# Routing of the next token tile interleaved with the marks and dots of the current one, in a sparse expert layer

## The chip, the cores and the metric

The kernel runs on one NeuronCore of a Trainium2 chip. Its engines are TensorE (PE; PEld is its weight loading), VectorE (DVE), ScalarE (ACT), GpSimd (POOL) and SyncE (SP), which issues DMAs. ACT and POOL issue DMAs too. The metric is the time of one execution in microseconds on the device, lower is better. Three timed runs of the kernel before gave 1714.51 to 1722.57 us, median 1716.66.

## The reference

A transformer block over 512 tokens of width 1024, in float32: four kinds of attention with gates, a layer norm, then an expert layer (PEER) and a second norm. The change is in the expert layer:

```
q = x @ wq                                  # 8 heads, 2 x 64
sub = q . subkeys                           # t, 8 heads, 2 halves, 128 keys
s_top, i_top = top_k(sub, 16)               # per token, head, half
cand = s_top[0][:, None] + s_top[1][None]   # 16 x 16 sums
sc, ci = top_k(cand, 16)
eid = i1 * 128 + i2                         # 8 x 16 experts of 16384
gate = softmax(sc)
h = gelu(x . u[eid]);  out = sum(gate * h * v[eid])
```

## The kernel before

The expert layer treats the four tiles of 128 tokens in two ways. For tile 0, the rows of `u` and `v` that each token chose are fetched by indirect DMA: fetch e brings 128 rows, one for each token (`get_u`, L512, 512 KB), and DVE takes 128 dot products with the tokens in one instruction (`dot`, L1126, a "dot" below; 128 in all). For tiles 1 to 3 (384 tokens) all 16384 experts are computed densely: 128 units of `u`, each a 512 KB load by SP (`load_unit`, L363), split into a high half by ACT (`split_hi`, L560) and a low half by POOL (`expert_lo`, L503), and multiplied by PE in 24 matmuls of 384 columns (L1362 to L1364). ACT applies gelu to a unit's result (L751) and stores it to DRAM. What a token does not choose is later multiplied by a gate of zero.

The gates of tiles 1 to 3 are therefore spread over all experts. DVE routes a tile (`route`, L1141): five passes over `sub` for the two top-8 rounds (`max`, `max_index`, `match_replace`, `max`, `max_index`, 16 instructions each), the candidates' sums, five passes over these, then index arithmetic in which one-hot tiles are written to PSUM (`hot`, L1208 to L1214), and the softmax; `pick_set` tells PE. PE transposes the picks (`turn_picks`, L1721), DVE copies them (`spread_picks`, L1233). Then, for each group of eight tokens, DVE builds 16-bit one-hot tiles (`mark`: `match` L1252, `left` L1253, two `right` L1256), and PE multiplies them into two banks of gates (`gates_of`, 16 matmuls, L1733). There are 16 groups for a tile, 48 in all. ACT copies the banks to `stage` (`take_gates`, L766), and after every four groups stores 2 MB to DRAM.

PE, ACT, DVE, POOL and SP each run their own in-order list, written out by unit number. The order around the change, before:

- units 0 to 15: DVE routes tile 0. Then for tiles b = 1, 2, 3: 14 units in which DVE routes tile b with 3 or 6 dots between its steps, then 16 units with one group of marks each and 30 dots spread over them (`dots_by`). Thus marks lie beside units 30 to 45, 60 to 75 and 90 to 105. From unit 106 (`TAIL`) on, the remaining dots are made beside the last 22 units.
- PE, in the marked units: unit k, then the gates of group k, which wait for DVE's `right_set`. Before the first of a tile: `turn_picks`, which waits for `pick_set`.
- ACT, in unit j: `split_hi(j+3)`, then the gelu of j. The gates of unit k's group are taken before unit k+1; those of a tile's last group after the gelu of the unit that follows.
- POOL, step k: `expert_lo(k)`, the low half for unit k+2, then `rows_to(dots_by(k-1) + 5)`: fetches into five slots; a fetch into a slot waits until the dot that used it is done. From unit 30 on.
- SP: the loads of the units in order. After load P-8 (unit 120) it waits until all 48 groups are taken and stored, and issues `load_gates(0, 0)`, 1.5 MB of gates that come back from DRAM; after load P-4 `load_gates(0, 1)`.

After unit 127 comes the value phase: 128 units of `v` on PE, each with its gates times gelus made by DVE (`times_gelu`, L1270), beside the fetched rows of `v` for tile 0. Its first unit needs the gate loads and all 128 dots, since DVE makes them first.

Of the kernel before, what the change touches and what calls it, by code (L numbers as in the profile page):

```python
# [21 lines left out]
F16 = mybir.dt.float16  # L22
# [3 lines left out]
P = 128  # L26
S = 512
NT = S // P
# [8 lines left out]
EH, EK = 8, 16  # L37
# [28 lines left out]
N_QUAD = DT // 4  # L66
MARKED = 8
# [3 lines left out]
FIRST_UNITS, ROUTE_UNITS, MARK_UNITS = 16, 14, 16  # L71
TAIL = FIRST_UNITS + 3 * (ROUTE_UNITS + MARK_UNITS)
ROUTE_DOTS, MARK_DOTS = (3, 6, 6), 30
U_SLOTS, V_SLOTS = 5, 6
# [5 lines left out]
def routed_at(j):  # L80

    return FIRST_UNITS + (j - 1) * (ROUTE_UNITS + MARK_UNITS)


def dots_before(b):

    return sum(ROUTE_DOTS[:b]) + MARK_DOTS * b


def dots_by(k):  # L90

    if k < FIRST_UNITS:
        return 0
    b, at = divmod(k - FIRST_UNITS, ROUTE_UNITS + MARK_UNITS)
    if k >= TAIL:
        return min(P, dots_before(3) + (P - dots_before(3)) * (k - TAIL + 1) // (P - TAIL - 4))
    if at < ROUTE_UNITS:
        return dots_before(b) + ROUTE_DOTS[b] * max(0, at - 6) // (ROUTE_UNITS - 7)
    return dots_before(b) + ROUTE_DOTS[b] + MARK_DOTS * (at - ROUTE_UNITS + 1) // MARK_UNITS
# [73 lines left out]
def peer_block(nc, xT, x_rows, w_units, u_units, v_rows, u_rows, sinks, ln1_g, ln1_b, subk, ln2_g, ln2_b,  # L173
# [3 lines left out]
    def at(name, kb, shape, dt=F32):  # L177
        return nc.alloc_sbuf_tensor_at(name, shape, dt, offset=base + int(kb * 1024))
# [65 lines left out]
    s_top = at("s_top", R + 8, [P, EH, 2, EK])  # L244
# [12 lines left out]
    right = [at(f"right{i}", R + kb, [P, 3, MARKED // 2, P, 2], F16) for i, kb in enumerate((22, 2))]  # L257
# [96 lines left out]
    with nc.Block() as block:  # L354
# [3 lines left out]
        def _(sp):  # L358
# [86 lines left out]
        def _(pool):  # L445
# [105 lines left out]
        def _(act):  # L551
# [203 lines left out]
            def expert_unit(j):  # L755

                split_hi(U_EXP + j + HI_AHEAD)
                gelu_of(j)
# [18 lines left out]
            def gate_exp(b):  # L777
                act.wait_ge(gexp_in, b + 1)
                act.activation(pick[:, 2, :], pick[:, 2, :], ACT.Exp).then_inc(gexp_done, 1)

            for k in range(FIRST_UNITS):
                expert_unit(k)
                if k == FIRST_UNITS - 4:
                    gate_exp(0)
            for b in range(1, NT):
                for k in range(ROUTE_UNITS):
                    expert_unit(routed_at(b) + k)
                    if k == 0 and b > 1:
                        take_gates(32 * (b - 1) - 2)
                        take_gates(32 * (b - 1) - 1)  # L790
                    if k == ROUTE_UNITS - 3:
                        gate_exp(b)
                for k in range(MARK_UNITS):
                    j, q = routed_at(b) + ROUTE_UNITS + k, 32 * (b - 1) + 2 * k
                    if k > 0:
                        take_gates(q - 2)
                        take_gates(q - 1)
                    expert_unit(j)
# [12 lines left out]

            for j in range(TAIL, P):
                expert_unit(j)
                if j == TAIL:
                    take_gates(N_QUAD - 2)
                    take_gates(N_QUAD - 1)
                if j >= P - 3:
                    gh_high(j - (P - 3))
# [15 lines left out]
        def _(dve):  # L834
# [306 lines left out]
            def route(b, dots_here=lambda: None):  # L1141
# [8 lines left out]
                for h, p in halves:  # L1150
                    ins = dve.max_index(i_top[:, h, p, 0:8], s_top[:, h, p, 0:8], work[:, h, p, :])
                settled(ins)
                for h, p in halves:
                    ins = dve.match_replace(work[:, h, p, :], s_top[:, h, p, 0:8], work[:, h, p, :], TAKEN)
                settled(ins)
                for h, p in halves:
                    ins = dve.max(s_top[:, h, p, 8:16], work[:, h, p, :])
                settled(ins)
                for h, p in halves:
                    ins = dve.max_index(i_top[:, h, p, 8:16], s_top[:, h, p, 8:16], work[:, h, p, :])  # L1160
                settled(ins)

                if b > 1:
                    dve.wait_ge(gate_full, 32 * (b - 1))
# [7 lines left out]
                dots_here()  # L1172
# [3 lines left out]
                settled(ins)  # L1176
                for h in range(EH):
                    ins = dve.max_index(c_pos[:, h, 0:8], c_top[:, h, 0:8], rows[:, h, :])
                settled(ins)
                for h in range(EH):  # L1180
                    ins = dve.match_replace(rows[:, h, :], c_top[:, h, 0:8], rows[:, h, :], TAKEN)
                settled(ins)
                for h in range(EH):
                    ins = dve.max(c_top[:, h, 8:16], rows[:, h, :])
# [6 lines left out]
                settled(ins)  # L1191
                pos = c_pos[:].rearrange("p h k -> p (h k)")
# [129 lines left out]
            dve.wait_ge(own_x, 1)  # L1322
            for b in range(1, NT):
# [3 lines left out]
                for k in range(MARK_UNITS):  # L1327
                    mark(P // MARKED * (b - 1) + k)
                    dots_to(dots_by(routed_at(b) + ROUTE_UNITS + k))
# [29 lines left out]
        def _(pe):  # L1359
# [380 lines left out]
            for b in range(1, NT):  # L1740
                for k in range(ROUTE_UNITS):
                    expert_unit(routed_at(b) + k)
                turn_picks(b)
                for k in range(MARK_UNITS):
                    expert_unit(routed_at(b) + ROUTE_UNITS + k)
                    for quad in (2 * k, 2 * k + 1):
                        gates_of(32 * (b - 1) + quad)
# [84 lines left out]
```

## Time and profile before

| | |
|---|---|
| median of 3 timed runs | 1716.66 us |
| profiled execution | 1707.7 us, of which the span is 1705.9 |
| busy share of the span | PE 97%, PEld 85%, DVE 73%, ACT 41%, POOL 49% |
| units 30 to 127 (from the first `turn_picks` to the value phase) | 664.8 to 1174.1 us |

Times in rows are in us from the span's start. A busy PE is not PE at its peak: matmuls are pipelined. PEclk is the mean granted TensorE clock, 1.00 being 2.4 GHz.

### The profile page before, as it was taken

The numbers are of one execution on the slowest core, as the hardware profiler recorded it, in microseconds if no ns is written. First come the engines' busy times: TensorE is split into PE (matmuls) and PEld (weight loads), VectorE is DVE, ScalarE is ACT, GpSimd is POOL, SyncE is SP. The second block draws the span as 40 slices with busy tenths as digits, with TensorE's granted clock in tenths as the row PEclk, the third lists the DMA queues.
The fourth block names the chain that finished last, engine by engine and source line by source line (L and its number), as shares of the span: only waits on it lengthen the run. The fifth ranks groups of instructions, "written<-read, shape, count | busy, mean of one in ns | idle before, by whom it ended". The sixth has DMA issues, their size and how long they took to land.

```text
span 1705.9 us, 24150 instructions
## 1 busy us (share of the span) xinstructions
PE 1651.9 (97%) x9013; PEld 1449.1 (85%) x9013; DVE 1251.1 (73%) x2462; ACT 691.9 (41%) x1030; POOL 831.9 (49%) x492
## 2 busy tenths in 40 slices
PE   9999999999999998899989989999999999999997
PEld 7778777788899998899989988999888888888886
DVE  3586894421255795999999999535888888888886
ACT  4545545422324344343443434333433333333332
POOL 6332233344633676776876677785524223332312
PEclk9999999999999999999999999999999999999999
DMA  5121122242422566997899689997999999999952
GB/s 203 63 75 62 50 75 74 87 148 87 161 74 71 177 208 236 343 379 233 291 379 364 222 290 367 375 372 284 394 401 354 375 382 358 375 376 353 385 200 86
DMA packets 126499, 417.61 MB, mean 245 GB/s; under 512 B 12976, under 2 KB 32432, under 8 KB 124848
## 3 DMA queue, kind: packets, MB, share of 16 engines
q1 hardware_dynamic: 70320, 232.81, 38.2%
q0 software_dynamic: 36864, 134.23, 21.0%
q10 hardware_dynamic: 19200, 49.03, 7.5%
q8 instruction: 72, 1.18, 0.3%
q14 instruction: 43, 0.35, 0.1%
HBM read 364.91 MB, written 50.86 MB: 244 GB/s over the span
## 4 chain that ended last, share of the span: by engine, by line
PE 76%; DVE 12%; DMA 5%; POOL 3%; issue 2%; ACT 2%; ACTq 0%; SPq 0%; DVEq 0%; POOLq 0%
PE ps L1362 14%; PE ps L1364 13%; PE ps L1363 13%; PE ps L1622 10%; PE ps L1621 10%; PE ps L1624 10%; DMA u_got<-u_rows,eid 4%; DVE right L1256 3%; DVE u_got L1126 2%; POOL w_lo L503 1%; PE ps L1474 1%; PE ps L1426 1%; POOL w_lo L459 1%; DMA raw<-w_units 1%; PE ps L1733 1%
## 5 line engine op out<-in xcount | busy, mean ns | idle before, releaser
L1362 PE MATMUL ps<-tok_hi,w_hi 128*128 128x384 f32 (+1 forms) x1472 | 531.1, 361 | 1.5 <-issue 1.5
L1364 PE MATMUL ps<-tok_hi,w_lo 128*128 128x384 f32 (+1 forms) x1472 | 521.7, 354 | 0.0
L1363 PE MATMUL ps<-tok_lo,w_hi 128*128 128x384 f32 (+1 forms) x1472 | 521.6, 354 | 0.0
L560 ACT ACTIVATE w_hi<-raw 128x1024 fp32r<-128x1024 f32 x330 | 349.2, 1059 | 391.0 <-PE ps L1624 288.4
L503 POOL TENSOR_TENSOR w_lo<-raw,w_hi 128x1024 fp32r<-128x1024 f32 x128 | 322.7, 2523 | 113.7 <-ACT w_hi L560 112.4
L459 POOL TENSOR_TENSOR w_lo<-raw,w_hi 128x1024 fp32r<-128x1024 f32 x76 | 182.2, 2401 | 315.0 <-ACT w_hi L560 314.9
L1362 PEld LDWEIGHTS ps<-tok_hi,w_hi 128*128 128x128 f32 x1472 | 280.4, 190 | 32.0 <-issue 12.3
L520 POOL DMA_INDIRECT v_got<-v_rows,eid x128 | 153.9, 1203 | 300.1 <-DVE own L1138 281.7
L1621 PE MATMUL ps<-w_hi,gh_hi 128*128 128x512 f32 x760 | 295.7, 389 | 0.0
L1622 PE MATMUL ps<-w_lo,gh_hi 128*128 128x512 f32 x760 | 295.7, 389 | 0.0
L1364 PEld LDWEIGHTS ps<-tok_hi,w_lo 128*128 128x128 f32 x1472 | 279.8, 190 | 18.1
L1363 PEld LDWEIGHTS ps<-tok_lo,w_hi 128*128 128x128 f32 x1472 | 280.4, 190 | 15.9
L1624 PE MATMUL ps<-w_hi,gh_lo 128*128 128x512 f32 x760 | 233.9, 389 | 0.0
L1120 DVE TENSOR_TENSOR w_lo<-raw,w_hi 128x1024 fp32r<-128x1024 f32 x126 | 156.3, 1241 | 73.6 <-ACT w_hi L560 73.6
L1126 DVE CUSTOM_DVE_ANT_0 u_got<-u_got,ps 128x1024 f32<-128x1024 f32 x128 | 152.2, 1212 | 66.4 <-DMA u_got<-u_rows,eid 66.1
L512 POOL DMA_INDIRECT u_got<-u_rows,eid x128 | 135.8, 1061 | 76.2 <-DVE h_own L1126 54.6
L751 ACT ACTIVATE gelu_t<-ps 128x384 f32<-128x384 f32 x120 | 59.0, 492 | 272.8 <-PE ps L1364 242.2
L1621 PEld LDWEIGHTS ps<-w_hi,gh_hi 128*128 128x128 f32 x760 | 142.7, 188 | 29.7
L1624 PEld LDWEIGHTS ps<-w_hi,gh_lo 128*128 128x128 f32 x760 | 142.6, 188 | 29.7
L1622 PEld LDWEIGHTS ps<-w_lo,gh_hi 128*128 128x128 f32 x760 | 142.6, 188 | 29.5
L1138 DVE SCALAR_TENSOR_TENSOR own<-v_got,w_own,own 128x1024 f32<-128x1024 f32 x126 | 159.8, 1278 | 0.0
L1256 DVE TENSOR_TENSOR right<-match,marks 128x1024 f16<-128x1024 f16 x96 | 101.0, 1090 | 0.0
(247 smaller groups left out, 1806.2 us busy)
## 6 DMA issues: line engine op xcount, KB each, us to landing
raw<-u_units SPq DMA_DIRECT2D x128, 512.0 KB, 4.7
raw<-v_rows SPq DMA_DIRECT2D x128, 512.0 KB, 6.7
raw<-w_units SPq DMA_DIRECT2D x78, 512.0 KB, 3.4
gate_d<-stage ACTq DMA_DIRECT2D x12, 2048.0 KB, 10.6
gelu_d<-gelu_t ACTq DMA_DIRECT2D x120, 192.0 KB, 4.7
gelu_in<-gelu_d SPq DMA_DIRECT2D x30, 768.0 KB, 8.1
gate_in<-gate_d SPq DMA_DIRECT2D x28, 768.0 KB, 12.5
gate_in<-gate_d SPq DMA_DIRECT2D x2, 1536.0 KB, 17.0
```

Source lines behind the costliest of these rows:

```text
L459: pool.tensor_tensor(lo_of(n), raw[:, n % RAW, :], hi_of(n).bitcast(F32), ALU.subtract).then_inc(lo_done, 1)
L503: pool.tensor_tensor(w_lo[:, n % RAW, :], raw[:, n % RAW, :], w_hi[:, n % RAW, :].bitcast(F32), ALU.subtract).then_inc(lo_pool, 1)
L560: act.activation(hi_of(n), raw[:, n % RAW, :], ACT.Copy).then_inc(hi_done, 1)
L1120: dve.tensor_tensor(w_lo[:, n % RAW, :], raw[:, n % RAW, :], w_hi[:, n % RAW, :].bitcast(F32), ALU.subtract).then_inc(lo_dve, 1)
L1126: dve.tensor_tensor_reduce(out=u_got[e % U_SLOTS][:], in0=u_got[e % U_SLOTS][:], in1=ps[:, 6:8, :].rearrange("p a n -> p (a n)"), scale=1. ...
L1138: dve.scalar_tensor_tensor(own[e % 2][:], v_got[e % V_SLOTS][:], w_own[:, e:e + 1], own[e % 2][:], ALU.mult, ALU.add).then_inc(fma_done, 1)
L1362: pe.matmul(out_, l_hi, r_hi, start=start, stop=False)
L1363: pe.matmul(out_, l_hi, r_lo, start=False, stop=False)
L1364: return pe.matmul(out_, l_lo, r_hi, start=False, stop=stop)
L1621: pe.matmul(o, l_hi[:, tile_], wh, start=start, stop=False)
L1622: pe.matmul(o, l_hi[:, tile_], wl, start=False, stop=False)
L1624: last = pe.matmul(o, l_lo[:, tile_], wh, start=False, stop=stop)
```

## The change

Routing of tile b+1 no longer has units of its own. `route(1)` runs after `route(0)`, before the marks of tile 1. Then, for each tile, DVE runs `route(b + 1)` with `between()` at 14 points in its passes; each call makes the marks and dots of a further share of the current tile's units (27 units by fifteenths), `marks_end()` makes what is left, and only then the index arithmetic of `route(b + 1)` follows, behind the wait for PE's last gates of tile b, which moves there. Marks of a tile spread over 27, 27 and 22 units (30 to 56, 62 to 88, 94 to 115), 76 in place of 48; 16 groups fall on these as whole numbers allow. Five units (57 to 61, 89 to 93) lie between. `TAIL` moves from 106 to 116. Dots follow a table, `DOT_PACE`: 3 before unit 30, 30 in each of the first two marked stretches, 2 in each gap, 42 in the third stretch, 19 in the last ten units up to 125. `s_top` moves to other addresses, and `right[1]` by half a KB. SP's first gate load moves from behind load 120 to behind load 123. ACT's exponent of the picks moves to the second unit of a gap. The low halves and fetches on POOL keep their order; only the name of the unit at which fetches open changes.

```diff
-FIRST_UNITS, ROUTE_UNITS, MARK_UNITS = 16, 14, 16
-TAIL = FIRST_UNITS + 3 * (ROUTE_UNITS + MARK_UNITS)
-ROUTE_DOTS, MARK_DOTS = (3, 6, 6), 30
+FIRST_UNITS = 16
+STEPS = 15
+ROUTE_AT = {1: FIRST_UNITS, 2: 57, 3: 89}
+MARK_AT = {1: 30, 2: 62, 3: 94}
+MARK_UNITS = {1: 27, 2: 27, 3: 22}
+TAIL = MARK_AT[3] + MARK_UNITS[3]
+DOT_PACE = ((FIRST_UNITS + 6, 0), (MARK_AT[1], 3), (ROUTE_AT[2], 33), (MARK_AT[2], 35), (ROUTE_AT[3], 65),
+            (MARK_AT[3], 67), (TAIL, 109), (P - 2, P))
...
+def groups_by(b, k):
+    return P // MARKED * (b - 1) + P // MARKED * k // MARK_UNITS[b]
+def groups_in(b, k):
+    return range(groups_by(b, k), groups_by(b, k + 1))
...
-    s_top = at("s_top", R + 8, [P, EH, 2, EK])
+    s_top = at("s_top", R + 35, [P, EH, 2, EK])
...
-                if j == P - 8:
+                if j == P - 5:
                     sp.wait_ge(gate_read, N_QUAD)
...
-                rows_to(dots_by(k - 1) + U_SLOTS if k >= FIRST_UNITS + ROUTE_UNITS else 3)
+                rows_to(dots_by(k - 1) + U_SLOTS if k >= MARK_AT[1] else 3)
...
+                    if j == (MARK_AT[b] - 3 if b == 1 else ROUTE_AT[b] + 1):
                         gate_exp(b)
...
                 for h, p in halves:
+                    if (h, p) == (EH // 2, 0):
+                        between()
                     ins = dve.max(s_top[:, h, p, 0:8], work[:, h, p, :])
                 settled(ins)
+                between()
...
+                marks_end()
+                if b > 1:
+                    dve.wait_ge(gate_full, 32 * (b - 1))
                 pos = c_pos[:].rearrange("p h k -> p (h k)")
...
+            def mark_units_to(b, n):
+                while marked[0] < n:
+                    for m in groups_in(b, marked[0]):
+                        mark(m)
+                    dots_to(dots_by(MARK_AT[b] + marked[0]))
+                    marked[0] += 1
+            def next_marks(b):
+                asked[0] += 1
+                mark_units_to(b, MARK_UNITS[b] * asked[0] // STEPS)
+            route(1, dots_here=lambda: dots_to(dots_by(MARK_AT[1] - 1)))
             for b in range(1, NT):
-                parts = iter([dots_before(b - 1) + ROUTE_DOTS[b - 1] * i // 3 for i in (1, 2, 3)])
-                route(b, lambda: dots_to(next(parts)))
                 spread_picks(b)
-                for k in range(MARK_UNITS):
-                    mark(P // MARKED * (b - 1) + k)
-                    dots_to(dots_by(routed_at(b) + ROUTE_UNITS + k))
+                marked[0], asked[0] = 0, 0
+                if b + 1 < NT:
+                    route(b + 1, lambda: next_marks(b), lambda: mark_units_to(b, MARK_UNITS[b]),
+                          lambda: dots_to(dots_by(MARK_AT[b + 1] - 1)))
+                else:
+                    mark_units_to(b, MARK_UNITS[b])
```

## Rows read from the trace of the kernel before

**Rows 1.** What PE waited for, units 30 to 127: total us, times, longest

```profile
PE ps L1733 <- DVE right L1256: 31.0, 14, 4.9
PE ps L1721 <- DVE pick L1225: 5.0, 1, 5.0
```

**Rows 2.** Windows: units 30 to 127, then tile 3's marks; busy us, clock, DMA, GB/s

```profile
664.80:1174.10 509.30, 473.30 (x3132) 462.97 (x3131) 427.03 (x884) 206.02 (x300) 378.32 (x226) 0.97 0.88 323
984.50:1080.30 95.80, 87.88 (x643) 84.74 (x644) 89.09 (x126) 39.73 (x62) 70.28 (x46) 0.95 0.93 345
```

**Rows 3.** Timeline of PE, tile 1's marks: start, us, engine, line; wait before

```profile
679.58 1.89 PE L1733 MATMUL ps<-right,left 128*128 128x128 f16 x16 [4.90 <-DVE right L1256]
...
692.54 1.10 PE L1733 MATMUL ps<-right,left 128*128 128x128 f16 x16
...
697.70 1.10 PE L1733 MATMUL ps<-right,left 128*128 128x128 f16 x16
```

**Rows 4.** Windows of 10 us in mark stages

```profile
670.00:680.00 10.00, 5.10 (x37) 4.78 (x35) 7.78 (x7) 2.57 (x5) 7.86 (x5) 0.93 1.01 362
680.00:690.00 10.00, 10.00 (x64) 9.84 (x63) 10.00 (x15) 4.16 (x7) 6.48 (x5) 0.73 0.74 242
...
1060.00:1070.00 10.00, 10.00 (x78) 9.68 (x76) 8.30 (x13) 4.90 (x8) 9.04 (x7) 1.00 1.01 417
```

**Rows 5.** Timeline of ACT, last units

```profile
1107.58 0.49 ACT L751 ACTIVATE gelu_t<-ps 128x384 f32<-128x384 f32 x1 [2.15 <-PE ps L1364]
...
1111.74 0.49 ACT L751 ACTIVATE gelu_t<-ps 128x384 f32<-128x384 f32 x1 [2.11 <-PE ps L1364]
...
1136.33 1.06 ACT L560 ACTIVATE w_hi<-raw 128x1024 fp32r<-128x1024 f32 x1 [3.29 <-DMA raw<-u_units]
```

**Rows 6.** Lines of DVE: busy us, mean ns

```profile
L1256 DVE TENSOR_TENSOR right<-match,marks 128x1024 f16<-128x1024 f16 x96 | 101.0, 1090 | 0.0
...
L1252 DVE TENSOR_TENSOR match<-numbers,marks 128x1024 f16<-128x1024 f16 x48 | 45.1, 940 | 0.1
L1253 DVE TENSOR_TENSOR left<-numbers,marks 128x1024 f16<-128x1024 f16 x48 | 32.6, 679 | 0.0
```

**Rows 7.** Timeline of DVE, tile 1's marks

```profile
672.23 1.22 DVE L1126 CUSTOM_DVE_ANT_0 u_got<-u_got,ps 128x1024 f32<-128x1024 f32 x1 [3.39 <-DMA u_got<-u_rows,eid]
...
682.93 3.46 DVE L1256 TENSOR_TENSOR right<-match,marks 128x1024 f16<-128x1024 f16 x2
686.31 1.21 DVE L1126 CUSTOM_DVE_ANT_0 u_got<-u_got,ps 128x1024 f32<-128x1024 f32 x1
...
687.45 1.21 DVE L1126 CUSTOM_DVE_ANT_0 u_got<-u_got,ps 128x1024 f32<-128x1024 f32 x1
...
689.80 1.28 DVE L1256 TENSOR_TENSOR right<-match,marks 128x1024 f16<-128x1024 f16 x2
```

**Rows 8.** Timeline of DVE and PE, routing of tile 2

```profile
765.88 3.18 DVE L1148 MAX8 s_top<-sub 128x8 f32<-128x128 f32 x16
...
798.95 1.26 DVE L1193 TENSOR_SCALAR c_part<-c_pos 128x128 uint32<-128x128 uint32 x1
...
801.78 2.30 DVE L1208 TENSOR_TENSOR ps<-c_row,iota 128x2048 f32<-128x2048 f32 x1
...
811.06 4.52 DVE L1208 TENSOR_TENSOR ps<-c_col,iota 128x2048 f32<-128x2048 f32 x1
...
824.56 0.49 PE L1721 MATMUL ps<-ident,pick 128*128 128x128 f32 x3
```

**Rows 9.** The page's line of POOL's low halves: busy us, mean ns

```profile
L503 POOL TENSOR_TENSOR w_lo<-raw,w_hi 128x1024 fp32r<-128x1024 f32 x128 | 322.7, 2523 | 113.7 <-ACT w_hi L560 112.4
```

**Rows 10.** The page's DMA issues: KB each, median us to landing

```profile
gate_d<-stage ACTq DMA_DIRECT2D x12, 2048.0 KB, 10.6
...
gate_in<-gate_d SPq DMA_DIRECT2D x2, 1536.0 KB, 17.0
```

**Rows 11.** Timeline of SP, last units

```profile
1116.72 0.38 SPq L395 DMA_DIRECT2D gate_in<-gate_d  x1
```

More of the change, by code:

```diff
@@ L77 @@
 GATE_GROUP, GELU_GROUP = 16, 4
[L80 to L87, printed above, removed]
 def dots_by(k):
[L92 to L99, printed above, removed]
+    for (k0, n0), (k1, n1) in zip(DOT_PACE, DOT_PACE[1:]):
+        if k < k1:
+            return n0 + (n1 - n0) * max(0, k + 1 - k0) // (k1 - k0)
+    return P
+def groups_by(b, k):
+    return P // MARKED * (b - 1) + P // MARKED * k // MARK_UNITS[b]
+def groups_in(b, k):
+    return range(groups_by(b, k), groups_by(b, k + 1))
 HEADS = [("C", h) for h in range(NH)] + [("D", h) for h in range(NH)] + \
@@ L256, in peer_block @@
     left = at("left", R + 16, [P, 3, MARKED // 2, P, 2], F16)
-    right = [at(f"right{i}", R + kb, [P, 3, MARKED // 2, P, 2], F16) for i, kb in enumerate((22, 2))]
+    right = [at(f"right{i}", R + kb, [P, 3, MARKED // 2, P, 2], F16) for i, kb in enumerate((22, 2.5))]
     gelu_t = at("gelu_t", R + 32, [P, 2, DT])
@@ L784, in _, with take_group @@
                     gate_exp(0)
+            def take_group(m):
+                take_gates(2 * m)
+                take_gates(2 * m + 1)
             for b in range(1, NT):
[L786 to L791, printed above, removed]
-                        gate_exp(b)
-                for k in range(MARK_UNITS):
[L794 to L798, printed above, removed]
+                for j in range(ROUTE_AT[b], MARK_AT[b]):
+                    expert_unit(j)
+                    if j == ROUTE_AT[b] and b > 1:
+                        for m in groups_in(b - 1, MARK_UNITS[b - 1] - 1):
+                            take_group(m)
+                    if j == (MARK_AT[b] - 3 if b == 1 else ROUTE_AT[b] + 1):
+                        gate_exp(b)
+                for k in range(MARK_UNITS[b]):
+                    for m in groups_in(b, k - 1) if k > 0 else ():
+                        take_group(m)
+                    expert_unit(MARK_AT[b] + k)
             def finish_norm(t):
@@ L814, in _ @@
                 if j == TAIL:
-                    take_gates(N_QUAD - 2)
-                    take_gates(N_QUAD - 1)
+                    for m in groups_in(3, MARK_UNITS[3] - 1):
+                        take_group(m)
                 if j >= P - 3:
@@ L1139, in fma, with route @@
                                              ALU.mult, ALU.add).then_inc(fma_done, 1)
-            def route(b, dots_here=lambda: None):
+            def route(b, between=lambda: None, marks_end=lambda: None, dots_here=lambda: None):
                 halves = [(h, p) for h in range(EH) for p in range(2)]
@@ L1171, in route @@
                                           ALU.add))
-                dots_here()
+                between()
                 rows = cand[:].rearrange("p h a c -> p h (a c)")
@@ L1176, in route @@
                 settled(ins)
+                between()
                 for h in range(EH):
@@ L1179, in route @@
                 settled(ins)
+                between()
                 for h in range(EH):
@@ L1182, in route @@
                 settled(ins)
+                between()
                 for h in range(EH):
@@ L1322, in _ @@
             dve.wait_ge(own_x, 1)
+            marked, asked = [0], [0]
+            def mark_units_to(b, n):
[8 more added lines that the diff above has]
+            route(1, dots_here=lambda: dots_to(dots_by(MARK_AT[1] - 1)))
             for b in range(1, NT):
-                parts = iter([dots_before(b - 1) + ROUTE_DOTS[b - 1] * i // 3 for i in (1, 2, 3)])
-                route(b, lambda: dots_to(next(parts)))
                 spread_picks(b)
-                for k in range(MARK_UNITS):
-                    mark(P // MARKED * (b - 1) + k)
-                    dots_to(dots_by(routed_at(b) + ROUTE_UNITS + k))
+                marked[0], asked[0] = 0, 0
[4 more added lines that the diff above has]
+                    mark_units_to(b, MARK_UNITS[b])
             for j in range(TAIL, P):
@@ L1740, in _ @@
             for b in range(1, NT):
-                for k in range(ROUTE_UNITS):
-                    expert_unit(routed_at(b) + k)
+                for j in range(ROUTE_AT[b], MARK_AT[b]):
+                    expert_unit(j)
                 turn_picks(b)
[L1744 to L1747, printed above, removed]
+                for k in range(MARK_UNITS[b]):
+                    expert_unit(MARK_AT[b] + k)
+                    for m in groups_in(b, k):
+                        gates_of(2 * m)
+                        gates_of(2 * m + 1)
             for j in range(TAIL, P):
```

14 lines of the change are left out of this document (12 added, 2 removed).

## The prediction

> **What bounds the kernel now.** I read the list of waits of PE first, because PE is busy for 97% of the span and every microsecond it stands still is in the time. Between units 30 and 127 it waits for two things only: 31.0 us for `right`, the last tile of a group's marks, and 5.0 us for a tile's picks [rows 1]. Both come from DVE.
>
> Next the windows. In those 509.3 us the granted clock is 0.97 on the mean [rows 2]: it is lost behind waits. After the 4.90 us wait at 679.58 [rows 3] the two windows around it show 0.93 and 0.73, so that wait cost another 10 x (0.07 + 0.27) = 3.4 us [rows 4].
>
> The floor of this stretch: gelus of neighbouring units without marks lie 4.16 us apart, which is a unit on PE [rows 5]; groups of neighbouring marked units lie 5.16 us apart, so a group's gates cost 1.0 us [rows 3]. 98 units and 48 groups are 407.7 + 48 = 456 us with the transposes. The stretch took 509.3, so 53 us are lost: 36.0 in waits and some 17 at the lower clock (3% of 509 is 15; the rest is rounding). These 53 us are all that the change can win in its place.
>
> Why does DVE come late? A group of marks takes 0.94 + 0.68 + 2 x 1.09 = 3.80 us [rows 6], about 3.5 as they follow each other (neighbouring dots of 1.21 us start 1.14 apart, so each overlaps by 0.07 [rows 7]). A marked unit has one group and 1.9 dots: 3.5 + 2.1 = 5.6 us of DVE beside 5.16 of PE. DVE is busy for 89.1 of the 95.8 us of tile 3's marks [rows 2].
>
> **The change, part by part.** *First two marked stretches.* 27 units and 16 groups are 27 x 4.16 + 16 = 128 us on PE. DVE has 16 x 3.5 = 56 us of marks, 30 x 1.14 = 34 of dots, and the passes of the next routing: 765.88 to 798.95 less two dots, 31 [rows 8]. That is 121, seven under PE. Fetches run five dots ahead, now 4.5 units and not 2.7. I leave 3 us of waits for both stretches together, since shares come in lumps; bounds 0 and 24 (below, marks that collide).
>
> *The first group* stays late: the row of dot 3 landed at 672.23 after a wait of 3.39 [rows 7], POOL still opens the fetches at unit 30, and the first half pass of routing stands ahead of that dot. 5.1 + 3.4 us of clock = 8.5, as before.
>
> *The two turns.* Here the change adds a wait on the path. The index arithmetic of `route(b + 1)` now waits for PE's last gates of tile b, and its one-hot tiles for ACT to have read them. Before, ten units of routing lay between. Count from PE's last gates. ACT takes them after the gelu of the next unit: 4.2 for the unit, 0.5 for the gelu [rows 5], some 1.7 for issuing its store and for two copies (an estimate, two gelus of this width and their gaps): 6.4. From the first one-hot tile to the transposes took 824.56 - 801.78 = 22.8 with four dots; with two it is 20.5. One of the one-hot tiles took 4.52 where its twin took 2.30, so 18.3 if nothing is in its way [rows 8]. The picks are thus ready at 24.7 to 26.9. PE arrives after five units, 20.8. It waits 3.9 to 6.1, say 5.5, twice, with up to 3.4 of clock behind each: 17.8. Queued behind DVE's waiting instruction are the first marks of the next tile, two units away, which still come in time. Before, one of three turns waited, 5.0 [rows 1].
>
> *Third marked stretch.* No routing is left, and it has 42 dots: DVE 56 + 48 = 104 us, PE 22 x 4.16 + 16 = 107.5. DMA is the rival here: 22 unit loads and 42 fetches of 0.524 MB, 22 gelu stores of 0.197, three of four gate stores of 2.1: 44.1 MB, 410 GB/s over PE's time. The best window of 10 us shows 417 [rows 4], tile 3's marks as a whole 345 [rows 2]. At 417 it costs nothing, at 345 it is 128 us, so 20 more. DVE, not DMA, set the 345, so I go by the upper row at 395: 4 us.
>
> The Trainium skill ("SBUF — State Buffer", Summary: rules for kernel authors) says to reckon about 358 GB/s between HBM and SBUF. By that the stretch takes 123 us, 16 more than PE. The row at 417 shows that this core alone goes past it for a window; none shows it for a stretch.
>
> *The end.* Dots now end at unit 125, not 123, and the gates end at unit 115, not 105. Count from the start of unit 116: ACT has the last group at 6.4 us, its store lands 10.6 later [rows 10], and SP, which holds load 124 back until then, issues the first gate load at 17. Before, a unit load queued behind that load: gates issued at 1116.72 [rows 11], that unit's high half begun at 1136.33 when it had landed [rows 5], 19.6 us. So unit 124 lands at 36.5; 1.1 for the high half [rows 5] and 2.5 for the low one [rows 9] bring it to 40. PE wants it after eight units, 33.3: 7 us late. The second gate load now comes directly behind. Such a load took 17.0 us to land [rows 10], at worst 15 more than unit 125's reserve; with POOL's fetches standing in the same stop I take 2. In all 9, bounds 0 (another order of landing) and 22. Before, it was 0: PE had no wait there [rows 1].
>
> At nothing: `s_top` and `right[1]` (addresses alone), the exponent (its input is written before the last marks, and its place is 15 us ahead of its use), POOL's order (unchanged). Half passes have no wait inside.
>
> *Sum.* 8.5 + 3 + 17.8 + 4 + 9 = 42 us lost, where 53 were: 11 us gained. The profiled execution goes from 1707.7 to 1696.7, and the median of timed runs, 9 us higher in the same kernel, from 1716.7 to **1705.7**.
>
> **Rivals.** *A, smooth (22%).* Turns meet nothing and cost 3.9 + 1.7, the third stretch and the lumps nothing, the end 3: 8.5 + 11.2 + 3 = 23, a gain of 30, 1686. For it: the seven spare us on DVE, and 417 GB/s. Against: turns are a chain with no slack.
>
> *B, no change (22%).* Marks take 4.0, not 3.5, as they no longer fall into step with POOL; then DVE has 129 us in the first two stretches and 104 + 8 in the third. With some 5 us in each place where I have 1.5 to 4, and the end at 14, the losses are 53: 1712 to 1720.
>
> *C, slower: marks collide (8%).* The place is `right`: two took 3.46 where two others took 1.28 [rows 7]. A group that always meets this takes 0.94 + 0.68 + 3.46 less overlaps, 4.7. DVE then has 140 us in each of the first two stretches (12 over PE) and 123 in the third (16 over): 8.5 + 24 + 17.8 + 16 + 9 = 75, slower by 22, 1739. It decides from a mean group of 3.5 + 7/16 = 3.9 us. Before, units of 5.16 us let dots lie beside POOL's halves; routing lumps break that step. Against: MAX8 and dots never stretched. In the Trainium skill's words ("SBUF — State Buffer", SBUF: two separate sides) DVE and GpSimd hold one port pair by an exclusive lock for an instruction's length; the two rows agree.
>
> *D, slower: DMA (12%).* The third stretch runs at 345 GB/s (20) and the gate loads come one after the other (22): 8.5 + 3 + 17.8 + 20 + 22 = 71, slower by 18, 1735; between this and B lies the skill's 358, with about 59 and 1722.
>
> *That it doesn't do what it says:* nothing on POOL moves, so that part of its description is worth nothing in any case.
>
> **Numbers.** My case has 36%, from 1697 to 1711. Half a percent, 8.6 us, is about what a measurement of this kernel can tell from no change. Faster by more: all of A and most of my case, 0.51. Within: the rest of mine and most of B, 0.30. Slower: C, D but its mild end, 0.19. The range 1682 to 1725 leaves out the far ends of A and most of C and D.
>
> **What would show it.** Right: PE's waits for `right` in the first two stretches shrink to one of some 5 us each or less; waits for picks appear at both turns, 4 to 6 each; units 124 and 125 wait for their low halves, by a few us. Wrong: waits for `right` throughout (groups above 3.9: C); no wait for picks (A); the third stretch above 115 us with DVE waiting for rows (D); more than 15 us in the last units.

## The result, and the profile after

| group of runs | before, median (lowest to highest, runs) | after, the same | ratio, 95% interval |
|---|---|---|---|
| first | 1720.36 us (1714.51 to 1722.57, 6) | 1710.73 (1707.16 to 1711.97, 6) | 0.9947 (0.9927 to 0.9966) |
| with c2 to c4 | 1721.3 (1703.81 to 1728.58, 25) | 1709.18 (1703.66 to 1715.47, 12) | 0.9950 (0.9924 to 0.9977) |
| with d1 to d3 | 1717.13 (1712.54 to 1727.57, 14) | 1710.44 (1705.52 to 1714.8, 9) | 0.9955 (0.9931 to 0.9979) |

The kernel after is 0.5% faster, 7 to 12 us, and none of the three intervals holds 1: 9.6 in the first group, where 11.0 were forecast (from 1716.7 to 1705.7). The profiled executions lie closer: 1707.7 before, 1707.2 after. That needs an explanation of its own, given with the first experiment and under *The sum*. Each profile shows one run, in places the quickest (b2, d1) or the slowest (b4, c4, d3) of its kernel, so waits and medians are held together with that in mind.

What PE waited for over the whole span, first the sums (total us, times, longest), the lines that answer to [rows 1]:

```profile
PE ps L1771 <- DVE right L1277: 19.3, 4, 6.5
PE ps L1759 <- DVE pick L1246: 10.9, 2, 5.4
PE ps L1400 <- ACT gelu_in L748: 6.8, 1, 6.8
...
PE ps L1659 <- DVE gh_lo L1298: 1.3, 1, 1.3
```

The sum is 38.3 us, not less than the 36.0 of before. But before it was 15 waits in three stretches, one of them at a turn; now it is eight, all but two above 5 us. One by one, from PE's timeline (start, us, wait ahead of it):

```profile
679.73 1.89 PE L1771 MATMUL ps<-right,left 128*128 128x128 f16 x16 [6.07 <-DVE right L1277]
828.59 0.90 PE L1759 MATMUL ps<-ident,pick 128*128 128x128 f32 x3 [5.43 <-DVE pick L1246]
985.24 0.90 PE L1759 MATMUL ps<-ident,pick 128*128 128x128 f32 x3 [5.43 <-DVE pick L1246]
1035.50 1.89 PE L1771 MATMUL ps<-right,left 128*128 128x128 f16 x16 [5.56 <-DVE right L1277]
1049.27 1.09 PE L1771 MATMUL ps<-right,left 128*128 128x128 f16 x16 [1.16 <-DVE right L1277]
1099.39 0.82 PE L1771 MATMUL ps<-right,left 128*128 128x128 f16 x6 [6.53 <-DVE right L1277]
1149.37 0.69 PE L1400 MATMUL ps<-tok_hi,w_hi 128*128 128x384 f32 x1 [6.84 <-ACT gelu_in L748]
1173.34 0.47 PE L1659 MATMUL ps<-w_hi,gh_hi 128*128 128x512 f32 x1 [1.28 <-DVE gh_lo L1298]
```

First group, two turns, three waits in the third stretch, two at the end; behind the first group nothing at all in the first two marked stretches. The value phase starts at 1173.3 (before 1173.9). From 664.8 that is 508.5 us over the floor of 456: 52.5 lost, of which 38.3 are waits. The other 14 I put down to the lower clock: PE's busy time in windows of 10 us, each times the part of the clock that it lacked, gives 12.7.

The first turn on DVE, beside [rows 8] (timeline; the wait is in brackets):

```profile
802.34 0.44 DVE L1214 TENSOR_SCALAR c_part<-c_pos 128x128 uint32<-128x128 uint32 x1 [4.69 <-PE ps L1771]
...
808.63 2.30 DVE L1229 TENSOR_TENSOR ps<-c_row,iota 128x2048 f32<-128x2048 f32 x1 [1.87 <-ACT stage L767]
...
817.91 4.76 DVE L1229 TENSOR_TENSOR ps<-c_col,iota 128x2048 f32<-128x2048 f32 x1
...
827.93 0.60 DVE L1246 TENSOR_TENSOR pick<-pick,g_sum 128x128 f32<-128x128 f32 x1
```

From PE's last gates (about 802.3) to the picks 26.2 us: the chain of the forecast, with the second one-hot tile stretched again (4.76 beside 2.30).

The third stretch, DVE's timeline:

```profile
1021.50 1.21 DVE L1129 CUSTOM_DVE_ANT_0 u_got<-u_got,ps 128x1024 f32<-128x1024 f32 x1
...
1029.27 1.22 DVE L1129 CUSTOM_DVE_ANT_0 u_got<-u_got,ps 128x1024 f32<-128x1024 f32 x1 [6.55 <-DMA u_got<-u_rows,eid]
...
1031.62 3.82 DVE L1277 TENSOR_TENSOR right<-match,marks 128x1024 f16<-128x1024 f16 x2
```

and in the timeline of all engines, what POOL and ACT had put into the queues:

```profile
1017.04 1.23 POOL L513 DMA_INDIRECT u_got<-u_rows,eid  x1 [0.16 <-issue]
1017.51 0.33 ACTq L775 DMA_DIRECT2D gate_d<-stage  x1
```

A "row" here is one fetch of 128 rows, 0.5 MB. Five slots back from the dot of 1029.27 (the fetch that reuses its slot is issued at 1030.77), its own fetch is the one of 1017.04: POOL was still issuing it when the 2 MB gate store of 1017.51 went out. The row is wanted at 1022.7 and comes 6.55 us late, 12 us after its issue. DVE goes on at 1029.27, meets POOL in `right` (3.82 for two, where 1.28 is the time of an undisturbed pair, [rows 7]), and PE stands until 1035.50. The wait at 1099.39 has the same history: a fetch issued from 1080.30, a store at 1080.43, a row 7.18 us late at 1093.16. A row with no store near it, issued at 996.68, took 6.0 us to its use at 1002.68. The store between the two, at 1051.06, made rows take 11 to 12 us as well, but VectorE, late by then, wanted them later and waited 0.6 and 1.9.

The end, from ACT's timeline:

```profile
1147.88 1.06 ACT L561 ACTIVATE w_hi<-raw 128x1024 fp32r<-128x1024 f32 x1 [12.76 <-DMA raw<-u_units]
...
1153.66 1.06 ACT L561 ACTIVATE w_hi<-raw 128x1024 fp32r<-128x1024 f32 x1 [4.34 <-DMA raw<-u_units]
```

Unit 124's load was issued at 1131.43, behind the first gate load of 1131.01, and lands 16.5 us later.

### The profile page after: what moved, and what is told of

It is laid out like the page before. It is cut to its first block, busy times and chain, and to the rows that moved or that the text cites. A ratio compares the mean times of both kernels' runs of the same rounds, so it can differ in the third digit from the quotient of the medians.

```text
span 1705.4 us, 24155 instructions
## 1 busy us (share of the span) xinstructions
PE 1648.8 (97%) x9013; PEld 1447.0 (85%) x9013; DVE 1268.0 (74%) x2462; ACT 693.1 (41%) x1030; POOL 865.2 (51%) x492
## 4 chain that ended last, share of the span: by engine, by line
PE 81%; DVE 8%; DMA 5%; POOL 3%; ACT 2%; issue 1%; ACTq 0%; SPq 0%; DVEq 0%
PE ps L1400 15%; PE ps L1402 14%; PE ps L1401 14%; PE ps L1659 10%; PE ps L1662 10%; PE ps L1660 10%; DMA u_got<-u_rows,eid 3%; PE ps L1771 2%; POOL w_lo L504 2%; PE ps L1512 1%; DVE u_got L1129 1%; DMA raw<-u_units 1%; PE ps L1464 1%; DVE right L1277 1%; POOL u_got L513 1%
## 5 line engine op out<-in xcount | busy, mean ns | idle before, releaser
L521 POOL DMA_INDIRECT v_got<-v_rows,eid x128 | 186.7, 1459 | 264.6 <-DVE own L1141 244.9
```

Source lines behind the costliest of these rows:

```text
L521: pool.indirect_dma_start(out=v_got[e % V_SLOTS][:], out_offset=None, in_=v_rows.rearrange("p a d -> (p a) d"), in_offset=bass.IndirectOff ...
```

## The experiments

Ratios are to the kernel before in the same group of runs; runs with the same letter share a chip. The kernel after has 0.9947, 0.9950 and 0.9955. Group b has no run of it, so b2 to b4 stand beside it only through these ratios. In the cuts of code, `...` marks what is left out, and the comments are mine.

**b1: the kernel before again.** No edit.

> The kernel before, unchanged, profiled a second time. In the first pair of profiles before and after lie 0.5 us apart (1707.7 and 1707.2), though the timed runs lie 9.6 us apart (1720.4 and 1710.7). Theory 1, a lucky profile: the profiled execution of before was a quick one of a kernel that varies by 8 to 15 us from run to run; then the second profile lies at 1714 to 1722, and the 7 to 14 us that it has more stand in units 30 to 127 as more waits for `right` or a lower clock (waits of 36.0 us become 42 or more). Theory 2, the gain is no gain of the stage: the second profile lies again at 1707 to 1709 with waits of 35 to 37 us, and what the timed runs differ by lies outside of what a profile shows.

Measured: 1713.85 us profiled (span 1712.1), its runs 1708.5 to 1724.0; ratio 1.0015 (0.9989 to 1.0042). PE's waits in sum:

```profile
PE ps L1733 <- DVE right L1256: 39.5, 17, 4.9
PE ps L1721 <- DVE pick L1225: 5.0, 1, 5.0
```

They are 44.5 us instead of 36.0, and the value phase starts at 1180.1 instead of 1173.9. Theory 1 holds: the waits are in its range (42 or more), the time just under its 1714 to 1722. Where most of the 8.5 us come from is seen in DVE's timeline of tile 1's marks:

```profile
704.26 3.85 DVE L1256 TENSOR_TENSOR right<-match,marks 128x1024 f16<-128x1024 f16 x2
708.04 1.21 DVE L1126 CUSTOM_DVE_ANT_0 u_got<-u_got,ps 128x1024 f32<-128x1024 f32 x1
...
711.53 3.85 DVE L1256 TENSOR_TENSOR right<-match,marks 128x1024 f16<-128x1024 f16 x2
...
718.79 3.85 DVE L1256 TENSOR_TENSOR right<-match,marks 128x1024 f16<-128x1024 f16 x2
```

and in POOL's beside it:

```profile
704.57 2.39 POOL L503 TENSOR_TENSOR w_lo<-raw,w_hi 128x1024 fp32r<-128x1024 f32 x1
709.53 0.95 POOL L512 DMA_INDIRECT u_got<-u_rows,eid  x1 [2.57 <-DVE h_own L1126]
710.78 1.03 POOL L512 DMA_INDIRECT u_got<-u_rows,eid  x1 [0.30 <-issue]
711.84 2.38 POOL L503 TENSOR_TENSOR w_lo<-raw,w_hi 128x1024 fp32r<-128x1024 f32 x1
```

This is a lockstep. POOL waits for a dot to free a slot, issues two fetches, and begins its low half 0.3 us after DVE began `right`, every time; `right` takes 3.5 to 3.85 instead of 1.28, a marked unit up to 7.27 us instead of 5.2, and PE waits 1.6 to 2.0 us in each of six neighbouring units (694 to 730). In the first profile of before three such units stand in a row (710 to 725). How many such units a run has would decide its time. In the group of c1, before spreads over 25 us (1703.8 to 1728.6, 25 runs) where after spreads over 12 (12 runs). The first profile of before, 1707.7, lies near the lower end of this. That before's usual runs lose their further microseconds in the same way is argued from these two profiles.

**b2: one unit more at the turns, 26 units of marks.**

```diff
-ROUTE_AT = {1: FIRST_UNITS, 2: 57, 3: 89}
+ROUTE_AT = {1: FIRST_UNITS, 2: 56, 3: 88}
-MARK_UNITS = {1: 27, 2: 27, 3: 22}
+MARK_UNITS = {1: 26, 2: 26, 3: 22}
...
-                    expert_unit(j)
                     if j == ROUTE_AT[b] and b > 1:
                         for m in groups_in(b - 1, MARK_UNITS[b - 1] - 1):
                             take_group(m)
+                    expert_unit(j)
```

> The kernel after with one unit more between a tile's last gates and the next tile's transposes (ROUTE_AT 56 and 88, 26 units of marks), and ScalarE takes the tile's last group ahead of the next unit's high half and gelu. Theory, the turn is a chain: from PE's last gates to the picks it takes 25.6 us at the first turn, of which 1.9 is the wait for ScalarE's copy (4.5 at the second); PE now arrives after six units, 25 us, and the copy comes some 4 us earlier. Both waits for picks (5.43 each) fall under 1 us and the low clock behind them goes: 11 us of waits and 5 to 7 of clock, 12 to 18 us faster than the kernel after, unless marks come late: the stage then has 124 us of PE for some 121 of DVE. Rival, VectorE is the bound of the marked stages: the waits for picks go, but waits for `right` of the same sum come in the first two stages, and the time stays within 4 us of the kernel after.

Measured: 1715.4 us, ratio 1.0013 (0.9995 to 1.0032). The waits for picks are gone, and the waits for `right` are now

```profile
PE ps L1771 <- DVE right L1277: 29.9, 12, 5.8
```

Seven of the twelve are new, in the first two stretches: 10.8 us in sum, as much as the turns had cost (10.9). The rival's mechanism holds, and the ratio is even worse than that of after: with a unit less for the same marks PE waits for DVE again. The profiled run took 1706.4 us, 9 under the median, so the median one may wait longer than this.

**b3: seven dots fewer in the third stretch.**

```diff
-... (ROUTE_AT[2], 33), (MARK_AT[2], 35), (ROUTE_AT[3], 65), (MARK_AT[3], 67), (TAIL, 109) ...
+... (ROUTE_AT[2], 36), (MARK_AT[2], 38), (ROUTE_AT[3], 72), (MARK_AT[3], 74), (TAIL, 109) ...
```

> The kernel after with 7 of the third stretch's 42 dots moved into the first two stretches (36, 72, 109 dots by their ends instead of 33, 65, 109). In the kernel after the third stretch waits 13.25 us for `right`. Theory, transfers: VectorE stands 6.6 and 7.2 us for a row that lies behind a 2 MB gate store. With 3.7 of 44.1 MB fewer the mean need falls from 410 to 376 GB/s over PE's time, the fetches run further ahead, and the waits for `right` fall from 13.25 to under 5 us: 8 to 12 us faster than the kernel after, of which up to 3 come back as waits in the first two stretches. Rival 1, the burst alone: what counts is not the mean but the store that stands ahead of a row; the two waits stay at 5 us or more and the time within 3 us. Rival 2, VectorE against GpSimd: no stretch is short of transfers; the moved dots come back as waits for `right` in the first two stretches, sum of waits unchanged at 38 us.

Measured: 1713.7 us, ratio 0.9997 (0.9977 to 1.0017). The third stretch's waits fell from 13.25 to 2.6 us, as the theory of transfers wants; but eight waits came up in the first two stretches behind the first group, 15.4 us. Each theory has half. The first two stretches have no VectorE to give. In the third, what fell is not what a store does to a row: the two latest rows, one issued with a store and one 1.6 us ahead of one, still took 13.2 and 11.8 us from issue to use (12.2 and 12.9 in the kernel after) and came 4.9 and 3.7 us late. PE hardly felt it, since seven dots fewer are also 8 us less work for VectorE. So that transfers are short there on the mean is not shown.

**b4: each gate store in four.**

```diff
-                act.dma_start(gate_d[body] ..., stage[body % 2] ...)
+                parts.extend((body, i) for i in range(4))
+                while parts and (len(parts) > 3 or body == NB - 1):
+                    store_part(*parts.pop(0))
...
+            # expert_unit(j), at its end: if parts: store_part(*parts.pop(0))
```

> The kernel after with each 2 MB gate store issued as four stores of 0.5 MB, one unit apart (the last of the twelve all at once); bytes and all else as they were. Theory, the burst: the waits of VectorE for rows (6.55 and 7.18 us) stand right behind a 2 MB store that keeps the transfers at 412 to 416 GB/s for 5 us; cut in four, a row has at most 0.5 MB ahead of it, some 1.3 us, so no wait for a row in the third stretch is above 3 us, the waits for `right` there fall from 13.25 to under 5, and the time by 8 to 12 us. Rival, the mean: the third stretch asks for 410 GB/s whatever the order; the waits come smaller and more often, their sum stays at 10 us or more, and the time within 3 us of the kernel after.

Measured: 1700.15 us, ratio 0.9923 (0.9897 to 0.9949). DVE's waits for rows from 985 to 1110 are

```profile
DVE u_got L1139 <- DMA u_got<-u_rows,eid: 9.0, 7, 2.8
```

where the kernel after has, in the same window,

```profile
DVE u_got L1129 <- DMA u_got<-u_rows,eid: 18.2, 6, 7.2
```

No row is more than 2.8 us late, and PE's waits in the stretch are four of 1.6 to 2.5, 8.1 in sum; under 5 was expected. The burst theory holds for the long waits. The rows that VectorE waited for by 1 us or more took 8.1 to 9.9 us from issue to use, where those issued beside a store of 2 MB took 12.2 and 12.9. What the split alone is worth is known only roughly, since the kernel after ran on other chips: 4 us by the ratios (0.9923 beside 0.995, with intervals that overlap), 9 to 11 by the medians; 8 to 12 were expected.

**c1: the kernel after again**, for comparison.

> The kernel after, unchanged, beside the kernel before on the same chip as the three that follow, so that they can be held against it. The timed runs gave 0.9947 of before; the two kernels before and after spread by 8 to 15 us from run to run, since VectorE has 2 to 7 us to spare in a marked stretch and small shifts decide whether `right` comes late. If the gain is real the ratio is again 0.992 to 0.997 (5 to 13 us faster). If the first comparison was a lucky one, the ratio is 0.998 to 1.003.

Measured: 0.9950, in the table above. The gain is real. Its profile has eight waits again, 38.8 us: the first group, two turns, three in the third stretch, two at the end.

**c2: gate loads late.**

```diff
-                if j == P - 5:        # wait for the stores, load_gates(0, 0)
+                if j == P - 2:
...
-                if j == P - 4:
-                    load_gates(0, 1)
...
+                if j == 2:            # behind the third value unit's load, own semaphore
+                    load_gates(0, 1)
```

> The kernel after with the first gate load issued behind load 126 instead of 123, and the second one (the gates of the first eight experts, wanted by the ninth value unit) behind the third value unit's load, with a semaphore of its own. In the kernel after, load 124 is held back until the last gate store has landed (issued at 1131.4 instead of some 1123) and then queues behind 1.5 MB: its high half starts at 1147.88 after 12.76 us, PE waits 6.84 us for unit 124. Theory, the order on SP: with loads 124 to 126 ahead of the gate load PE's wait in the last units falls under 1.5 us, the last rows come earlier too (they stand behind the low half of unit 124), and the value phase starts 6 to 9 us earlier: 1698 to 1705 where the kernel after has 1707 to 1712. Rival, the last stretch is short of transfers as a whole (338 GB/s on the mean, 0.93 of the queues' time): units 124 to 127 come in time but the first gates come late, the wait moves from `gelu_in` to `gh_lo`, and the time stays within 3 us.

Measured: 1701.06 us, ratio 0.9906 (0.9875 to 0.9937), 8.1 us under after in its group. The 6.6 us wait of c1 for unit 124 became

```profile
PE ps L1403 <- ACT gelu_in L749: 0.2, 1, 0.2
```

and the value phase starts at 1166.1 instead of 1175.6. The order on SP it was.

**c3: the first gate load where it stood before** (`P - 8`), all else as after.

> The kernel after with this part of the change undone: the first gate load stands again behind load 120 (P - 8) and not behind load 123 (P - 5), all else as after. SP then holds load 121 until the last gate store has landed at about 1130; PE wants unit 121 at about 1137, and it lands 17 to 20 us after that, with the halves at about 1152. Theory, the order on SP: PE waits some 12 to 18 us for unit 121 instead of 6.84 for unit 124, and the time is 6 to 12 us longer than that of the kernel after. Rival, the last stretch is short of transfers as a whole: the same bytes have to come, the wait is only moved, and the time stays within 3 us.

Measured: 1716.35 us, ratio 0.9983 (0.9960 to 1.0005), 7.2 us over after. PE waits 11.43 us for the unit that is held back; 12 to 18 were expected, and the time is right. So 7 us of the change's gain hang on this one line; without it the change would have been lost in the noise.

**c4: all mended.** The split of b4, the loads of c2, and a turn without the squeeze:

```diff
-ROUTE_AT = {1: FIRST_UNITS, 2: 57, 3: 89}
-MARK_AT = {1: 30, 2: 62, 3: 94}
+ROUTE_AT = {1: FIRST_UNITS, 2: 55, 3: 88}
+MARK_AT = {1: 28, 2: 61, 3: 94}
...
-                    if j == (MARK_AT[b] - 3 if b == 1 else ROUTE_AT[b] + 1):
+                    if j == (MARK_AT[b] - 5 if b == 1 else ROUTE_AT[b] + 1):
...
-                rows_to(dots_by(k - 1) + U_SLOTS if k >= MARK_AT[1] else 3)
+                rows_to(dots_by(k - 1) + U_SLOTS if k >= MARK_AT[1] - 1 else 3)
```

with b2's early taking of a tile's last group. The two units come from tile 1's routing, where DVE had stood 7.9 us for an exponent that ACT made late.

> The kernel after with four things at once: gate stores in four parts; gate loads late, as in the second run of this group; tile 1's marks from unit 28 on (its exponent five units ahead, rows fetched one unit ahead), so that six units instead of five lie between a tile's last gates and the next transposes while each of the first two tiles keeps its 27 units; and ScalarE takes a tile's last group ahead of the next unit. Theory, each loss is a mechanism of its own and they add: first group from 6.1 to under 3, turns from 10.9 to under 2, third stretch from 13.25 to some 5 (8.1 with the stores alone), end from 8.1 to under 2: 38 us of waits become 12, with the clock behind them 30 us or more faster than the kernel after, 1680 or less. Rival, VectorE bounds the three stretches: what is taken away in one place comes back as waits for `right`, as in the kernel with one unit more at the turns (29.9 us in 12 waits instead of 19.3 in 4); then waits stay at 25 us or more and the time at 1695 or more.

Measured: 1677.09 us, ratio 0.9758 (0.9720 to 0.9796), 32 us under after. PE's waits for `right` are

```profile
PE ps L1784 <- DVE right L1288: 13.3, 6, 4.3
```

and 18.9 us with those at the end and early in the value phase (12 were expected), none at the turns. The mechanisms add, as far as the groups can be held together: 8.1 for c2, 14.1 for the turns alone (d1 below) and 4 to 11 for the split make 26 to 33, and 32 were measured.

**d1: the turn of c4 alone.**

> The kernel after with the third part of the mended kernel alone: tile 1's marks from unit 28, its exponent five units ahead, rows fetched one unit ahead, six units at the turns with 27 units of marks kept for tiles 1 and 2, ScalarE takes a tile's last group ahead of the next unit. Whole gate stores and the gate loads stay as in after. The earlier kernel with six units at the turns had squeezed the marks into 26 units and was not faster. Theory, the turn is a chain and the squeeze gave its gain back: with 27 units kept, waits for picks fall from 10.9 to under 2 us, the first group's from 6.1 to 4.3, no new waits for `right` in the first two stretches; third stretch (13 us) and end (8 us) stay; 12 to 20 us faster than the kernel after. Rival, the gain of the mended kernel is that of stores and gate loads, which relieve the transfers: then this kernel is within 4 us of after.

Measured: 1696.34 us, ratio 0.9879 (0.9854 to 0.9904), 14.1 us under after. No wait for picks, first group 4.24, and in the first two stretches three others of 0.9 to 1.8, 3.7 in sum, where none were expected. Held beside b2, with 10.8 of new waits there, it shows that the length of the turn and the room for the marks are two things: b2 took the one from the other.

**d2: c4 with whole stores.**

> The mended kernel without the split: gate stores of 2 MB again, the rest mended (turns, first group, gate loads). It tells what the store's size is worth where nothing else is late. Theory, the burst: two rows wait 5 to 7 us behind a store in the third stretch, PE's waits for `right` there are 9 to 13 us instead of 7.3, and the time is 4 to 8 us over the mended kernel's (0.976 of before): 0.978 to 0.981. Rival: the third stretch is set by VectorE against GpSimd, and the split is worth nothing: within 2 us of the mended kernel, 0.975 to 0.977.

Measured: 1690.90 us, ratio 0.9846 (0.9817 to 0.9874). The split is worth more than the 4 to 8 us expected here: 15 us by the ratios (0.9846 beside 0.9758, from two groups), 14 by the medians, 9 between the two profiled runs. The third stretch's waits are 15.7 us, two of them above 5, where c4 has 7.3 with none above 2.6. One more is left at the end, 3.15.

**d3: c4 with three dots moved** out of the third stretch (34, 68, 109 in b3's line).

> The mended kernel (all four parts) with three of the third stretch's 42 dots moved into the first two stretches, one and two (34, 68, 109 by their ends). In the mended kernel the first two stretches have two waits for `right` (4.3 and 1.8 us), the third four (7.3 us). Theory, the third stretch is short of transfers and the first two have some 7 us of VectorE to spare each: the third's waits fall by 2 to 5 us and at most 2 come back; 1 to 5 us faster than the mended kernel, 0.973 to 0.976 of before. Rival, there is no slack left: every dot moved comes back as a wait, as in the kernel that moved seven; 0.977 or more.

Measured: 1672.46 us, ratio 0.9730 (0.9704 to 0.9755), the fastest of all; but c4's interval overlaps this one, so that the three dots gained anything is not shown. One wait of 1.6 us came up in the second stretch, and the third is left with 3.35. Its windows from 985 to 1110 (us, then busy us of PE, PEld, DVE, ACT, POOL; granted clock, DMA share, GB/s):

```profile
985.00:1110.00 125.00, 121.14 (x851) 118.15 (x850) 105.67 (x146) 54.63 (x83) 103.42 (x69) 1.00 1.00 384
```

and the kernel after in the same window:

```profile
985.00:1110.00 125.00, 111.50 (x759) 108.67 (x760) 105.75 (x147) 47.61 (x72) 91.21 (x61) 0.93 0.90 334
```

In the same window (in d3 the stretch ends at 1086, in the kernel after at 1113) PE is busy 9.6 us longer, at the full 2.4 GHz, and transfers run at 384 GB/s for 125 us.

**d4: the kernel after a third time.**

> The kernel after, unchanged, on the chip of this group, so that the three above can be held against it: 0.994 to 0.996 of before as in the two comparisons so far. If it comes out at 0.990 or under, or at 0.999 or over, the differences between kernels of this size depend on the chip, and those of other groups have to be read with that.

Measured: 0.9955, in the table above. Its profiled run (1713.2 us) has 40.2 us of waits.

## Why the prediction was right, and where it was wrong

*The turns, right.* 5.5 us of wait each were forecast, 5.43 measured twice, in three profiles within 0.02. The chain came to 26.2 us of the 24.7 to 26.9 worked out; b2 and d1 took it away. That it would be two waits instead of one held.

*The first group, right in size, not in its reading.* 5.1 forecast, 6.07 measured (5.93 to 6.66). That it stays late because fetches open late holds in part: in c4 they open a unit earlier, and 4.26 is left, since `match` and `right` then meet POOL's low halves (2.81 us, and 3.83 for the pair).

*The end, right.* 7 us late for unit 124 and 2 more; 6.84 and 1.28 measured. The rule behind it, a unit load that stands behind 1.5 MB, is what c2 and c3 move by 8.1 and 7.2 us.

*First two marked stretches, right in the sum, wrong in its reason.* 3 us were left for them, nothing was measured. But I counted seven spare us of DVE in each, and b2 and b3 show that there were hardly any. The profile after says why. Behind the first group, VectorE is busy for nearly all of both stretches (the columns of d3's windows above):

```profile
681.60:802.00 120.40, 120.40 (x839) 118.04 (x839) 115.47 (x296) 53.37 (x79) 91.62 (x53) 0.99 0.87 312
836.00:958.00 122.00, 122.00 (x861) 119.48 (x860) 121.66 (x300) 54.73 (x81) 96.87 (x53) 1.00 0.87 316
```

and the marks cost more, in the lines that answer to [rows 6] (busy us, mean ns):

```profile
L1277 DVE TENSOR_TENSOR right<-match,marks 128x1024 f16<-128x1024 f16 x96 | 101.6, 1098 | 0.0
L1274 DVE TENSOR_TENSOR left<-numbers,marks 128x1024 f16<-128x1024 f16 x48 | 49.1, 1024 | 0.0
L1273 DVE TENSOR_TENSOR match<-numbers,marks 128x1024 f16<-128x1024 f16 x48 | 48.7, 1015 | 0.5
```

`right` costs what it did, `left` 1.02 instead of 0.68, `match` 1.02 instead of 0.94. Of the 48 `left` 41 took 0.67 to 0.69, and seven took 2.87 to 3.26, each beside a low half on POOL; before, all 48 took 0.67 to 0.69. A group takes 1.02 + 1.02 + 2 x 1.10 = 4.24 us (4.23 and 4.27 in c1's and d4's profiles), 0.43 more than in the first profile of before and 0.23 more than in b1's; less the 0.3 of overlaps that is 3.9, just the point from which rival C was to decide, and near the 4.0 of rival B. 16 x 0.43 = 7 us: the reserve is spent on POOL. C's picture was wrong besides. It took the units of before to be in a favourable step with POOL and the change to break it; b1 shows a bad step, `right` beside a low half in unit after unit. But the change doesn't make the meetings fewer, since a group costs more after it. It gives them room: with 27 units for 16 groups a stretched mark doesn't reach PE, where in a marked unit of before, 5.6 us of DVE beside 5.16 of PE, it does. That is the change's own gain in the marks. The Trainium skill ("SBUF — State Buffer", SBUF: two separate sides) has VectorE and GpSimd hold a shared port pair by an exclusive lock; b1's trace agrees with it, where the pair of `right` lost 2.57 us (3.85 beside 1.28) to a low half of 2.38 or 2.39.

*The third stretch, the step that failed.* It was priced at 4 us, by a mean: 44.1 MB at 395 GB/s. It cost 13.25 us of waits (13.6 and 15.6 in the other two profiles) and the clock behind two of them. The mean doesn't tell: from 985 to 1110 the kernel after moved 334 GB/s with 13.25 us of waits, and d3 384 GB/s with PE waiting 3.35 in its stretch. What I left out is the burst: a 2 MB store issued beside a row of 0.5 MB, in a stretch where that row is wanted 5 us later and VectorE, with 104 us of work beside 107.5 of PE, can't make up for it. b4 and d2 show the burst. b3 shows the want of room: the rows beside its whole stores took 11.8 and 13.2 us, but with seven dots fewer PE waited 2.6. Rival D had priced this stretch at 20 us, by transfers at 345 GB/s; the size nearly came, by another mechanism. The Trainium skill's 358 GB/s ("SBUF — State Buffer", Summary: rules for kernel authors) is passed by 384 over 125 us, so it was no bound here.

*The lower clock, too dear.* I put up to 3.4 us behind a long wait. 52.5 lost less 38.3 waited leaves 14; on six long waits that is 2.4 each at most. A lower clock costs only the time in which PE works, and part of the windows that I summed was the wait itself, as at the second turn (the columns of d3's windows above):

```profile
980.00:990.00 10.00, 4.76 (x19) 4.76 (x20) 8.80 (x13) 1.39 (x2) 6.01 (x4) 0.66 0.56 197
```

PE is busy for 4.76 of these 10 us, so the 0.66 cost 1.6 there, not 3.4.

*The sum.* By these sizes the loss is 52.5, not 42, and against before's profile nothing is gained: 0.5 us. Held against that profile, the 53 of rival B came out, though not in its way: the first two stretches lost nothing behind the first group, and the third more. The timed gain of 7 to 12 us would then be there because the usual run of before is worse than the profiled one, by the lockstep; from so few profiles this is argued. Two profiles that lie at the median of their timed runs, b1 (1713.9 beside 1714.2) and c1 (1709.4 beside 1709.2), bear it out in part, on two chips: from the first transposes to the value phase 515.0 and 510.6 us, with 39.5 and 20.2 of waits for `right`, 44.5 and 38.8 of waits in all. I carried before's 9 us between profile and median over to after; after has 3.5 (1707.2 to 1710.7). The two errors have opposite signs: 10.5 of loss too little, 5.5 of that distance too much, 5.0 us in all between 1705.7 and 1710.7. The mechanism of the gain, DVE late for `right` in the marked units before and no longer in the first two stretches after, was right; its size was met by luck.

## What to carry to other kernels

When a stage's time is set by an engine with a few per cent to spare, look for a step with another engine that repeats itself: equal offsets in two timelines, unit after unit, cost more than their mean shows, and one profile can miss them, so profile the reference twice when it spreads. Work moved from a full stretch must go to one with measured room, not to one with reckoned room; b2 and b3 gave back all they won. A transfer is priced by what stands ahead of it in the queues as well as by its bytes: the same bytes in four stores were worth 9 to 15 us once the rest was mended.

## What the hardware showed beyond that

Take the 0.5 MB rows that VectorE waited for by 1 us or more in the third stretch. From issue to use they took 11.1 to 12.9 us when a 2 MB store from another engine's queue went out during their issue or up to 5 us before it (the kernel after and d2), 8.1 to 10.1 where the stores were of 0.5 MB (b4, c4 and d3), and 6.0 with no store near (the kernel after). And the stretching on VectorE is not confined to the pair of `right`: in the profile after the first group's `left` takes 3.15 us where 0.68 is usual, and an index step (`c_row`, 128x128) 2.76 where its neighbours take 0.28; the 128 dots all stayed at 1.20 to 1.22 us.
